# Nine clears of the gate table issued in front of U instead of between GpSimd's splits

**Profiler page.** One profiled execution on the slowest core, in us unless ns is written; L12 is line 12 of the kernel. 1 busy time (PEld: TensorE's weight loads), 2 busy tenths in 40 slices (PEclk: granted clock), 3 DMA queues, 4 the chain that ended last, 5 costly groups with the idle time before them and its releaser, 6 DMA issues.

```text
span 982.9 us, 17813 instructions
## 1 busy us (share of the span) xinstructions
PE 956.6 (97%) x6799; PEld 886.0 (90%) x6799; DVE 824.4 (84%) x1503; ACT 543.9 (55%) x857; POOL 376.7 (38%) x233
## 2 busy tenths in 40 slices
PE   8999999999995999999999999999999999999996
PEld 8999999989995999999999999888888888888884
DVE  6989989884999988987699998887876878987866
ACT  5586756464452454545577767544445444445542
POOL 1010100004994787776887866122231222200002
PEclk9999999999997999999999999999999999999999
DMA  9988977665883787887766666898879899987661
GB/s 359 412 304 280 358 270 250 218 198 189 287 275 83 196 203 184 209 199 191 187 149 164 168 172 156 284 320 291 302 273 384 298 321 320 331 297 219 214 194 43
DMA packets 86661, 239.58 MB, mean 244 GB/s; under 512 B 26928, under 2 KB 27952, under 8 KB 84912
## 3 DMA queue, kind: packets, MB, share of 16 engines
q1 hardware_dynamic: 59536, 207.94, 63.0%
q0 software_dynamic: 26752, 30.49, 13.6%
q10 hardware_dynamic: 288, 0.01, 0.0%
HBM read 227.84 MB, written 10.55 MB: 243 GB/s over the span
## 4 chain that ended last, share of the span: by engine, by line
PE 77%; DVE 13%; ACT 4%; DMA 2%; issue 2%; SPq 1%; POOL 1%; POOLq 0%; ACTq 0%; DVEq 0%
PE px L1304 35%; PE pw L963 12%; PE pw L964 12%; PE pw L965 12%; DVE gate L1749 2%; DVE w_lo L1366 2%; DMA raw<-in_w 2%; DVE ada L1400 1%; PE px L1279 1%; DMA raw<-in_ws 1%; PE px L1271 1%; ACT oh_g L637 1%; ACT hi L637 1%; DVE ada L1375 0%; PE pv L963 0%
## 5 line engine op out<-in xcount | busy, mean ns | idle before, releaser
L637 ACT ACTIVATE w_hi<-raw 128x1024 fp32r<-128x1024 f32 x308 | 324.7, 1058 | 293.6 <-PE px L1304 159.3
L1366 DVE TENSOR_TENSOR w_lo<-raw,w_hi 128x1024 fp32r<-128x1024 f32 x285 | 345.9, 1222 | 89.9 <-ACT w_hi L637 88.6
L963 PE MATMUL pw<-a_hi,w_hi 128*128 128x240 f32 (+1 forms) x1248 | 348.6, 279 | 10.7 <-DVE w_lo L1366 10.4
L964 PE MATMUL pw<-a_lo,w_hi 128*128 128x240 f32 (+1 forms) x1248 | 345.7, 277 | 0.0
L965 PE MATMUL pw<-a_hi,w_lo 128*128 128x240 f32 (+1 forms) x1248 | 345.6, 277 | 0.0
L589 POOL DMA_INDIRECT gates_spill<-gate,place x128 | 235.9, 1843 | 80.4 <-issue 46.6
L963 PEld LDWEIGHTS pw<-a_hi,w_hi 128*128 128x128 f32 x1248 | 237.1, 190 | 12.5 <-DVE w_lo L1366 10.9
L964 PEld LDWEIGHTS pw<-a_lo,w_hi 128*128 128x128 f32 x1248 | 237.1, 190 | 0.0
L965 PEld LDWEIGHTS pw<-a_hi,w_lo 128*128 128x128 f32 x1248 | 237.0, 190 | 0.0
L1304 PE MATMUL px<-w_lo,ws_hi 128*128 128x512 f32 x512 | 159.0, 389 | 0.0
L1304 PE MATMUL px<-w_hi,ws_hi 128*128 128x512 f32 x512 | 159.0, 389 | 0.0
(11 more groups left out here) (368 smaller groups left out, 1254.4 us busy)
## 6 DMA issues: line engine op xcount, KB each, us to landing
raw<-in_u SPq DMA_DIRECT2D x128, 512.0 KB, 4.6
raw<-in_v SPq DMA_DIRECT2D x128, 512.0 KB, 4.4
raw<-in_ws SPq DMA_DIRECT2D x52, 512.0 KB, 5.4
ada<-in_ada SPq DMA_DIRECT2D x20, 512.0 KB, 7.0
ada<-in_w_ada SPq DMA_DIRECT2D x16, 512.0 KB, 7.6
gates_spill<-zero POOLq DMA_DIRECT2D x16, 512.0 KB, 7.2
g_row<-gates_spill SPq DMA_DIRECT2D x32, 256.0 KB, 5.3
raw<-in_w SPq DMA_DIRECT2D x7, 1024.0 KB, 11.8
```

The costliest lines, as they stand in the source:

```text
L637: return nc.scalar.activation(out, in_, ACT.Copy, **kw)
L963: nc.tensor.matmul(out, lh, rh, start=start and x == 0, stop=False)
L964: nc.tensor.matmul(out, lh, rl, start=False, stop=False)
L1366: v.tensor_tensor(w_lo[:, m % RING], raw[:, m % RING], w_hi[:, m % RING].bitcast(F32), ALU.subtract).then_inc(lo_ready, 1)
```

**Starting point.**

| what | value |
| --- | --- |
| time, median of 3 runs | 985.0 us (981.62 to 985.46) |
| the profiled execution, its own time | 984.65 us, span 982.9 us, granted clock 0.992 |
| TensorE, VectorE, ScalarE, GpSimd busy | 97%, 84%, 55%, 38% of the span |
| GpSimd's splits in U (line 521) | 22, mean 2589 ns; 20.7 us idle before them, 20.5 of it before the first |
| a clear (line 555) | 16, median 780 ns of GpSimd's time, 7.2 us from issue to landing |
| clears now between splits in U | 9, from 239.15 to 282.88 us |
| the gate subtraction (line 1749) | 4, median 226 ns, longest 21894 ns |
| TensorE's pace in U | 24 matmuls a piece; ScalarE's rounding of two pieces every 5.37 us |

**Task.**

```python
def peer(h, wq, subkeys, u_tab, v_tab):
    q = (xc @ wq).reshape(tc, H, 2, PEER_HALF)
    s = einsum('thpd,hpnd->thpn', q, subkeys)
    sv, si = top_k(s, K)                              # K = 16, both halves of the key
    cand = sv[:, :, 0, :, None] + sv[:, :, 1, None, :]
    cidx = si[:, :, 0, :, None] * NK + si[:, :, 1, None, :]
    best, pos = top_k(cand.reshape(tc, H, K * K), K)
    eidx = take_along_axis(cidx, pos)
    gates = softmax(best)
    act = gelu(einsum('td,thkd->thk', xc, u_tab[eidx]))
    return einsum('thk,thkd->td', gates * act, v_tab[eidx])
...
x = layer_norm(DEEPNORM_ALPHA * x + gt1 * (mixed @ w_out), ln1_g, ln1_b)
h2 = x * (1.0 + sc2) + sh2
x = layer_norm(DEEPNORM_ALPHA * x + gt2 * peer(h2, ...), ln2_g, ln2_b)
```

**Change tried.** The clears 7 to 15 were issued by GpSimd after every second split of U, without a wait of their own. Now they are issued in front of U, ahead of the accumulating load of piece 45, each behind a count of finished low parts: 24, 27, 29, 32, 35, 38, 41, 44 and, for the last, 47. (Piece 45 doesn't count.) The splits in U then follow one another directly.

```diff
             def clear(first, last):
 
                 for n in range(first, last):
-                    if n < 7:
-                        pool.wait_ge(lo_ready, 4 + 46 * n // ZERO_DMAS)
+                    pool.wait_ge(lo_ready, 4 + 46 * n // ZERO_DMAS)
                     pool.dma_start(table[n].rearrange("i (a f) -> i a f", f=ZERO),
                                    zero[:, :].unsqueeze(1).broadcast_to([P, NK * P // ZERO // ZERO_DMAS, ZERO])) \
                         .then_inc(zero_landed, 16)
...
-            clear(5, 7)
+            clear(5, 12)
+            clear(12, ZERO_DMAS)
 
             pool.wait_ge(neg_ready, 1)
             pool.dma_start(w_lo[:, ADDED % RING], piece_src(ADDED), accum_op=ALU.add).then_inc(lo_added, 16)
...
             pool.wait_ge(lo_ready, lo_count(UP - 1))
             for m in range(UP, UP + POOL_PIECES):
                 split_lo(m)
-                n = 7 + (m - UP) // 2
-                if (m - UP) % 2 and n < ZERO_DMAS:
-                    clear(n, n + 1)
 
             pool.wait_ge(zero_landed, 16 * ZERO_DMAS)
```

**Predicted.** The prediction took TensorE, busy 97% of the span, to bound the kernel. Its terms, minus 12, plus 12 and plus 1 us, gave 986 us, range 980 to 996.

**After the run.** Run time stayed within half a per cent, up by 0.26%.

| | before | after |
| --- | --- | --- |
| time, median of 14 runs each | 984.89 us (981.62 to 986.32) | 986.63 us (986.07 to 987.7) |
| the profiled execution, and its span | 984.65 us, 982.9 us | 986.35 us, 984.6 us |
| gate subtraction in U, the held one | 21.9 us | 0.23 us |
| VectorE's first split after GpSimd's 22, start in the timeline | 310.33 us | 313.04 us |
| TensorE's one long wait around the start of U | 10.1 us, for that split | 12.0 us, for piece 45 |

The ratio is 1.0026, with a 95% interval of 1.0016 to 1.0036. So the change is slower by 0.26%, a difference that is small and real.

What follows compares the result with a forecast made beforehand.

Steps and rivals of the forecast that it cites:

- The hold in U: VectorE's gate subtraction in U, 21.9 us against a 226 ns median, is held off by GpSimd's back-to-back splits and clears.
- What freeing it is worth: In U, VectorE's split comes near 299 instead of 310; TensorE regains 10.1 us and about 2 us of slow matmuls: minus 12.
- The late load: Before U, piece 45's accumulating load goes out at about 220, lands near 228.5; about 10 us wait, 2 us slow matmuls.
- Contention from the other eight clears: Spread over the stage before U, the other eight clears add perhaps 1 us.
- The rival: In U, GpSimd's short pauses don't let VectorE through, nothing is won, and the late load leaves 997 us; slower, chance 0.32.

**Why the prediction was right, and which terms of it were off.**

The main cause of the outcome: the change removes one wait of TensorE and makes another of about the same size. In U it frees VectorE from GpSimd; before U it puts the accumulating load of piece 45 behind a clear that waits for two pieces later than it, so that TensorE waits 12.0 us for that load. With the load alone put back in front of that clear the kernel took 972.4 us; with the late load alone, and the clears where they were, 996.23 us; with the clears moved and the load late, which is the change, 986.63 us; the kernel before, with the hold and the early load, takes 984.89 us.

- **The hold in U.** The prediction read a 21.9 us VectorE operation of 64 elements a partition as held off by GpSimd's unbroken splits and clears, up to a pause of GpSimd at 291.1. Right: the pause is there, 0.06 us long, from 290.99 to 291.05. With filler subtractions on GpSimd in place of the clears, and no DMA issued there, the operation took 24.7 us and the kernel 985.29 us; with one input from PSUM it took 0.22 us among the same splits and clears, and the kernel 972.27 us. The Trainium skill bears on this under "SBUF — State Buffer": by section "Who interferes with whom" a VectorE instruction with two SBUF inputs contends with a GpSimd instruction that reads SBUF. By that page's section "Summary: rules for kernel authors" the second of the two to issue blocks until the first finishes. An estimate by that rule is a price of at most one split, about 2.4 us. The changed kernel's trace agrees, for an operation that took 2.40 us beside one split; the trace of the kernel before does not, with 21.9 us, eight whole splits and the rest of a ninth, where they followed on each other, and the measurement decides.
- **What freeing it is worth.** Foretold: VectorE waits for ScalarE's exponential at about 292.5 and splits near 299, TensorE gets back 10.1 us and 2 us of slow clock, 12 us in all. With the clears moved and the load back in front of the last one, VectorE waited 9.7 us for the exponential, the split came at 298.92, and no long wait was left. The kernel took 11.0 us less than the kernel before in the same runs (972.4 against 983.4), and between the two profiled executions the spans differ by 12.5 us. Right, also in size.
- **The late load.** Foretold: out at 220, landed at 228.5, a wait of 10 us and 2 us of slow matmuls, 12 us. Too small by 2 us, and this is the term that was mis-sized. It went out at 220.18, but landed at 230.25, 10.1 us later, where the prediction had carried over the 8.0 us of the trace before (220 and 8.0 make 228.0, not the 228.5 that it wrote). TensorE waited 12.0 us, then ran 4.3 us at a granted clock of 0.50, and the two cost 14.2 us (986.63 less 972.4). Why the load took longer is not settled. Behind a clear issued 0.6 us ahead of it on the same queue it took 10.1 us, issued as late with no clear just ahead 8.7 us; but at its early time it took 8.0, 9.0, 9.2 and 9.4 us in four traces. So 8.0 was the shortest of the landings seen, and that the clear added the rest is argued, not shown.
- **Contention from the other eight clears.** Foretold: perhaps 1 us. No run or trace shows it: with the eight clears spread over the stage before U and the load early, GpSimd's first split of U began at 234.51, in the kernel before at 234.45. The time agrees, 972.4 us with all clears moved and the load early, 972.27 us with the clears left in U and the hold taken away by an input in PSUM.

So minus 12, plus 12, plus 1 was measured as about minus 12, plus 14, plus 0. The two sizes that were off, 2 us too little and 1 us too much, partly cancelled, so that 986 us came so close to 986.63 is in part luck. The rival, that pauses of 0.6 us are too short to let VectorE through and the time is 997 us, fell: the subtraction ran in such a pause in 0.23 us, and in the kernel before the hold ended in a pause of 0.06 us.

**What to carry to other kernels.**

Before moving an instruction forward on an engine's queue, look at what stands behind it there and at what the moved one waits for: here a clear that could have waited held a load that could not, and swapping the two issues turns a loss of 0.26% into a gain of 1.1%. A VectorE operation that takes many times the time of its fellows while GpSimd works is worth a look at its operands: one input moved to PSUM gave the whole 12 us without moving any DMA. And when a change is forecast to win and lose in two places, a kernel for each half shows it, since the sum alone, 0.26%, would have read as no effect.

**What the runs showed of the hardware that was not expected.**

- The hold lasts over many GpSimd instructions, not one: 21.9 us over eight whole splits and the rest of a ninth, with clears between, and 24.7 us with filler subtractions in place of the clears. In the kernel before it ended in a pause of GpSimd of 0.06 us. In the changed kernel, though, an operation got through after 2.40 us at the seam of two splits with no pause between them, and in the kernel before none did for 21 us. One thing differs in the traces: at the seam that let VectorE through the second split's record starts 0.04 us before the first one's ends, at the seams inside a hold 0.09 to 0.54 us before. Whether that is the reason is not shown.
- The hold does not seem to come in every execution. Of 37 runs of the kernel before one took 972.76 us, and of ten with filler subtractions on GpSimd one took 972.51 us, both the time of a kernel without the hold. No profile of such an execution was taken, so that it ran without the hold is an inference from its time. With one input in PSUM one run of seven took 980.97 us instead of about 972.3; its cause is open. The changed kernel, in whose trace the subtraction isn't held, kept within 986.07 to 987.7 us.
